# The samples' scores ahead of the prompt's four blocks in both cross-attentions

**Profile.** How to read it: one execution, slowest core, us unless ns; L and a number is a source line. 1 busy time by engine, 2 the same in 40 slices (tenths; PEclk the granted TensorE clock), 3 DMA queues, 4 the chain that set the end, 5 groups by cost and what they waited for, 6 DMA issues and landing times. The chain is left out here.

```text
span 3174.5 us, 44526 instructions
## 1 busy us (share of the span) xinstructions
PE 2564.2 (81%) x17937; PEld 1897.6 (60%) x17937; DVE 1857.0 (58%) x2161; ACT 958.3 (30%) x1339; POOL 179.1 (6%) x268
## 2 busy tenths in 40 slices
PE   5967887777867899997877777868569999999992
PEld 4755665276652688885666555744445665665662
DVE  4366785395331545435556654322459989989983
ACT  2102231001220100002221221200258878878861
POOL 1130000310100000000000000000100000000001
PEclk8977888757878899998989888879789999999995
DMA  4564223431505122122122112114279999999973
GB/s 149 139 190 168 87 99 108 133 116 54 212 0 199 67 107 107 72 83 107 57 107 110 57 73 90 54 53 186 71 275 384 388 377 387 385 380 387 386 284 87
DMA packets 156880, 537.70 MB, mean 169 GB/s; under 512 B 15787, under 2 KB 51543, under 8 KB 149057
## 3 DMA queue, kind: packets, MB, share of 16 engines
q1 hardware_dynamic: 122018, 439.46, 36.9%
q0 software_dynamic: 18528, 85.75, 8.0%
q10 hardware_dynamic: 16128, 9.64, 1.1%
HBM read 501.55 MB, written 45.80 MB: 172 GB/s over the span
## 5 line engine op out<-in xcount | busy, mean ns | idle before, releaser
L720 PE MATMUL scalar_unit<-arena,weight_parts 128*128 128x260 bf16 (+1 forms) x4032 | 481.8, 282 | 81.1 <-DVE arena L1807 67.3
L720 PEld LDWEIGHTS scalar_unit<-arena,weight_parts 128*128 128x128 f16 (+1 forms) x4032 | 400.1, 100 | 160.0 <-issue 45.7
L720 PE MATMUL vector_unit<-arena,weight_parts 128*128 128x260 bf16 (+1 forms) x3936 | 451.6, 277 | 40.2 <-DVEq L2216 18.6
L720 PEld LDWEIGHTS vector_unit<-arena,weight_parts 128*128 128x128 f16 (+1 forms) x3936 | 388.8, 99 | 98.2 <-DVEq L2216 18.7
L1282 PE MATMUL vector_unit<-weight_parts,arena 128*128 128x512 bf16 (+3 forms) x1536 | 318.9, 364 | 3.7 <-PE scalar_unit L1244 3.0
L1282 PEld LDWEIGHTS vector_unit<-weight_parts,arena 128*128 128x128 f16 (+1 forms) x1536 | 148.3, 98 | 150.7 <-issue 8.0
L2639 DVE SCALAR_TENSOR_TENSOR weight_parts<-stream_ring,weight_parts 128x2048 f16<-128x2048 f32 (+2 forms) x108 | 204.8, 1940 | 21.6 <-ACT weight_parts L1666 21.3
L2639 DVE SCALAR_TENSOR_TENSOR weight_parts<-arena,weight_parts 128x2048 f16<-128x2048 f32 (+2 forms) x106 | 196.5, 1896 | 27.4 <-ACT weight_parts L1666 27.4
L1756 DVE TENSOR_TENSOR weight_parts<-stream_ring,weight_parts 128x4096 bf16<-128x4096 f32 (+3 forms) x45 | 184.2, 4094 | 1.5
L1666 ACT ACTIVATE weight_parts<-stream_ring 128x2048 bf16<-128x2048 f32 (+2 forms) x108 | 170.6, 1631 | 10.6 <-PE scalar_unit L1282 10.1
L1325 ACT ACTIVATE squares<-residual 128x520 f32<-128x520 f32 x56 | 35.7, 637 | 457.3 <-DVEq L1818 402.3
(11 more groups left out here) (477 smaller groups left out, 3424.0 us busy)
## 6 DMA issues: line engine op xcount, KB each, us to landing
stream_ring<-in_expert_w_gu SPq DMA_DIRECT2D x80, 1024.0 KB, 9.6
arena<-in_expert_w_gu SPq DMA_DIRECT2D x80, 1024.0 KB, 9.3
arena<-in_expert_w_dn SPq DMA_DIRECT2D x64, 704.0 KB, 8.3
stream_ring<-in_expert_w_dn SPq DMA_DIRECT2D x64, 704.0 KB, 8.4
stream_ring<-in_mem_kv SPq DMA_DIRECT2D x16, 2048.0 KB, 7.7
stream_ring<-in_ffn_w_gu SPq DMA_DIRECT2D x11, 2048.0 KB, 7.9
stream_ring<-in_xattn_wkv SPq DMA_DIRECT2D x8, 2048.0 KB, 7.9
stream_ring<-in_w_in_odd SPq DMA_DIRECT2D x8, 2048.0 KB, 8.6
```

The costliest lines, as they stand in the source:

```text
L720: ins = mm(u[0:cols, a * 512:a * 512 + w], weight if i else weight.bitcast(F16), x.bitcast(F16) if j else x, start=(k == 0 and i + j == 0) ...
```

**Old kernel.**

| | us |
|---|---|
| median of three runs | 3177.26 |
| lowest, highest | 3173.38, 3179.24 |
| the profiled execution, its own time | 3176.19 |
| its span in the trace | 3174.5 |
| PE busy | 2564.2 (81%) |
| DVE busy | 1857.0 (58%) |
| ACT busy | 958.3 (30%) |

**Reference program.**

```python
def cross_attn(h, kv, wq, wo):
    B, T = h.shape[:2]
    q = (h @ wq).reshape(B, T, X_HEADS, X_HD) * (X_HD ** -0.5)
    s = jnp.einsum('bqhd,bmhd->bhqm', q, kv[:, :, 0].astype(q.dtype)).astype(jnp.float32)
    p = jax.nn.softmax(s, axis=-1).astype(q.dtype)
    o = jnp.einsum('bhqm,bmhd->bqhd', p, kv[:, :, 1].astype(q.dtype)).reshape(B, T, X_HEADS * X_HD)
    return o @ wo
```

**Change tried.** In `cross`, on each of the three engines, the part that makes the samples' scores (on VectorE also the padded queries, the maximum and the scaled probabilities, on ScalarE the exponentials) moves from behind the loop over the prompt's four blocks to ahead of it. The transposes of the samples' probabilities, the second padded tile and the samples' value products stay behind the loop. The order of the loads is not changed. The moved lines are the same on both sides; the removed ones are cut to their first and last lines here.

```diff
@@ TensorE
+            pe.wait_ge(sem("qxp_ready"), due("qxp_ready"))
+            pe.wait_ge(sem("vector_unit_free"), due("vector_unit_free"))
+            u = take_unit["vector"]()
+            for b in range(NB):
+                if b % 2 == 0:
+                    s, filled = next_slot("memkv")
+                    pe.wait_ge(sem(f"slot_ready{s}"), filled)
+                    mk = slot_view(s, 2, DC, MEM)
+                for c in range(DC):
+                    ins = mm(u[0:32, 0:MEM], QXP[:, b * DC + c, :], mk[:, b % 2, c, :], start=(b == 0 and c == 0),
+                             stop=(b == NB - 1 and c == DC - 1))
+                if b == NB - 1:
+                    ins.then_inc(sem("vector_unit_ready"), 1)
+                    pe.wait_ge(sem("vector_unit_ready"), due("vector_unit_free", 0))
+                    pe.sem_inc(sem(f"slot_free{s}"), 1)
+                elif b % 2:
+                    ins.then_inc(sem(f"slot_free{s}"), 1)
             scores(0)
             for qb in range(QB):
...
                 ins.then_inc(sem("vector_unit_ready"), 1)
-            pe.wait_ge(sem("qxp_ready"), due("qxp_ready"))
...
-                    ins.then_inc(sem(f"slot_free{s}"), 1)
             pe.wait_ge(sem("xs_probs"), due("xs_probs"))
@@ ScalarE
+            act.wait_ge(sem("xs_max"), due("xs_max"))
+            A(XS, XS, ACT.Exp, bias=small[0:32, 104:105], accum_out=small[0:32, 105:106]).then_inc(sem("xs_exp"), 1)
+            act.wait_ge(sem("xs_exp"), sent("xs_exp"))
             exp_scores(0)
             for qb in range(QB):
...
-            act.wait_ge(sem("xs_max"), due("xs_max"))
-            A(XS, XS, ACT.Exp, bias=small[0:32, 104:105], accum_out=small[0:32, 105:106]).then_inc(sem("xs_exp"), 1)
-            act.wait_ge(sem("xs_exp"), sent("xs_exp"))
@@ VectorE
+            V.memset(QXP[:, :, :], 0.0).then_inc(sem("vector_steps"), 1)
+            dve.wait_ge(sem("vector_steps"), sent("vector_steps"))
+            dve.wait_ge(sem("qx_ready"), due("qx_ready"))
+            for b in range(NB):
+                for h in range(4):
+                    ins = V.tensor_copy(QXP[:, b * DC + 2 * h:b * DC + 2 * h + 2, 4 * b + h], QX[:, 2 * h:2 * h + 2, S + b])
+                    ins.then_inc(sem("vector_steps"), 1)
+                    dve.wait_ge(sem("vector_steps"), sent("vector_steps"))
+            dve.sem_inc(sem("qxp_ready"), 1)
+            dve.wait_ge(sem("vector_unit_ready"), due("vector_unit_ready"))
+            u = next_unit()
+            V.tensor_copy(XS, u[0:32, 0:MEM]).then_inc(sem("vector_unit_free"), 1)
+            dve.wait_ge(sem("vector_unit_free"), sent("vector_unit_free"))
+            V.tensor_reduce(small[0:32, 104:105], XS, AX, ALU.max, negate=True).then_inc(sem("vector_steps"), 1)
+            dve.wait_ge(sem("vector_steps"), sent("vector_steps"))
+            dve.sem_inc(sem("xs_max"), 1)
+            dve.wait_ge(sem("xs_exp"), due("xs_exp"))
+            V.reciprocal(small[0:32, 105:106], small[0:32, 105:106]).then_inc(sem("vector_steps"), 1)
+            dve.wait_ge(sem("vector_steps"), sent("vector_steps"))
+            V.tensor_scalar(XS, XS, small[0:32, 105:106], None, ALU.mult).then_inc(sem("vector_steps"), 1)
+            dve.wait_ge(sem("vector_steps"), sent("vector_steps"))
+            dve.sem_inc(sem("xs_probs"), 1)
             shift_scores(0)
             for qb in range(QB):
...
-            V.memset(QXP[:, :, :], 0.0).then_inc(sem("vector_steps"), 1)
...
-            dve.sem_inc(sem("xs_probs"), 1)
             dve.wait_ge(sem("vector_unit_ready"), due("vector_unit_ready"))
             u = next_unit()
             V.memset(XST[:, :, :], 0.0).then_inc(sem("vector_steps"), 1)
```

More of the change, by code:

```diff
@@ L2231, in shift_scores @@
                 dve.wait_ge(sem("xmax"), sent("xmax"))
[L2233 to L2249, removed]
             V.memset(QXP[:, :, :], 0.0).then_inc(sem("vector_steps"), 1)
@@ L2271, in cross @@
             dve.sem_inc(sem("xs_probs"), 1)
+            shift_scores(0)
+            for qb in range(QB):
+                if qb + 1 < QB:
+                    shift_scores(qb + 1)
+                m = 132 + 8 * (qb % 2)
+                dve.wait_ge(sem("xexp"), due("xexp"))
+                V.reciprocal(small[:, m:m + 4], small[:, m:m + 4]).then_inc(sem("vector_steps"), 1)
+                dve.wait_ge(sem("vector_steps"), sent("vector_steps"))
+                V.tensor_tensor(XP[:, qb % 2], XP[:, qb % 2], small[:, m:m + 4].rearrange("p (a b) -> p a b", b=1).broadcast_to([P, 4, MEM]), ALU.mult).then_inc(sem("xprobs"), 1)
+                dve.wait_ge(sem("xprobs"), sent("xprobs"))
+                dve.wait_ge(sem("vector_unit_ready"), due("vector_unit_ready"))
+                u = next_unit()
+                got = u[:, :].rearrange("p (a b) -> p a b", a=8)
+                V.tensor_copy(AO[:, 0, :, qb * P:(qb + 1) * P], got).then_inc(sem("vector_steps"), 1)
+                dve.wait_ge(sem("vector_steps"), sent("vector_steps"))
+                V.tensor_tensor(AO[:, 1, :, qb * P:(qb + 1) * P].bitcast(F16), got, AO[:, 0, :, qb * P:(qb + 1) * P], ALU.subtract).then_inc(sem("vector_unit_free"), 1)
+                dve.wait_ge(sem("vector_unit_free"), sent("vector_unit_free"))
             dve.wait_ge(sem("vector_unit_ready"), due("vector_unit_ready"))
```

**Forecast.** The prediction took the chain handed between TensorE, VectorE and ScalarE as the bound in a cross-attention. Taking 15.8 us for three hidden pieces and 1 us for the clock off 3177.26 us, it gave 3160.5 us, range 3154 to 3167.

**Effect.** New time over old: 0.9944, so faster.

The changed kernel took 3158.20 us (median of five runs, 3154.96 to 3163.32), the kernel before 3177.26 us. The ratio is 0.9944 with a 95% interval of 0.9929 to 0.9958: 19 us less. The profiled execution took 3154.96 us. The work is the same; what shrank is idle time.

The account below looks back on a forecast made before the run.

Parts of the forecast that it names:

- Clearing hidden: Ahead of the prompt, clearing the padded queries runs on idle VectorE during the query projection, hiding 2.29 us per cross-attention.
- copies hidden except 3.6 us: Ahead of the prompt's first scores, the 32 query copies (6.47 us) are hidden for 2.9 us; 3.6 us stay.
- Softmax hidden: The samples' softmax, 2.70 us between scores and turned probabilities, runs while TensorE makes the prompt's first scores.
- Sum of the three: Clearing, query copies and samples' softmax leaving the chain: 7.9 us for a cross-attention, 15.8 us for both.
- The loads stay as they were.: In the cross-attentions, value loads come earlier but only two fit into the ring; no gain counted.
- The clock adds a little: Samples' scores, slowed about 2.2 of 32 us, may regain part behind the dense projection; 1 us counted for both cross-attentions.
- some 4 had been expected: Ahead of the prompt, the samples' scores follow the dense projection after a gap of only some 4 us.
- as had been feared: The value products, which then follow the sparse prompt, may lose as much clock as the scores get back.
- The feared way to lose: Clock falls ahead of the scores, stays half through scores, prompt and value products: over 10 us each, about 3184 us.

**Why the prediction was right.**

The measured outcome, 3158.2 against 3177.3 us, comes from small VectorE work for the samples that stood between large pieces of TensorE work and now stands beside them. In the traces the two cross-attentions are 19.9 us shorter, and 14.8 of these are that work: in each, 8.9 us of clearing and copying the samples' padded queries left the place behind the prompt and 3.9 us came back ahead of it, and 2.6 us of the samples' softmax went under the prompt's first scores. The strongest proof: with only the padded queries' clearing and copies moved ahead, and the samples' scores and softmax left behind the prompt, the kernel took 3154.4 us against 3179.9 us beside it. TensorE's wait of 11.46 us for those copies was gone in both cross-attentions, 22.9 us. The value loads under the prompt play no part: TensorE's wait for a load in the value products was 0.8 us before and 0.9 us after, and the loads came as before in the run that gained most.

- **Clearing hidden, 2.3 us for a cross-attention; copies hidden except 3.6 us.** Right, a little too high. The first products behind the transposes of the values start 3.9 us later, since the hand-over from ScalarE to the copies and on to TensorE costs another 0.3 us, and the stretch behind the prompt lost 8.9 us. Put back into the chain together with the softmax, the clearing delayed the scores by 2.2 us.
- **Softmax hidden, 2.7 us.** Right: the stretch from the scores to the value products shrank by 2.6 us, and put back together with the clearing the softmax cost 2.2 us of its own, between the last value eviction and the clearing for the turned probabilities.
- **Sum of the three, 15.8 us for both cross-attentions.** The chain's own terms, with 0.15 us of hand-over, came to 7.4 us each, 14.8 us. The other 5 of the 19.9 us in the traces come from the waits for loads (2.1), the prompt (2.6) and the value products (0.5), where the prediction counted nothing or, with 1 us for the clock, looked elsewhere. So it is in part luck that the forecast of 16.8 us less came as near as it did to the measured 19.1.
- **"The loads stay as they were."** This step failed in size. The samples' scores waited 2.0 and 2.2 us for their third and fourth 2 MB loads behind the prompt, and 1.0 us ahead of it: 2 us for both. In the kernel before, one of the two loads needed 9.0 us from its issue to the first product that uses it, instead of 7.9; the same split shows in the experiments (1.7 and 1.9 us of wait with the scores behind the prompt, 0.5 to 0.75 us with them ahead). Why a load is a microsecond slower there was not tried and stays open.
- **"The clock adds a little", 1 us.** The size was low and the place wrong. The scores did not get their clock back: the first two loads' products took 16.1 and 16.5 us after the change, 16.3 before, because TensorE stood idle for 5.3 us ahead of them (some 4 had been expected), and within this gap the granted clock fell from 1.00 to 0.50 and stayed there for the first 4 to 5 us of the scores. With the gap filled by products that are not used, the scores ran at 1.00 and took 28.7 us instead of 31.2 and 31.5. What gained instead was the prompt, by 1.2 and 1.4 us, with the granted clock at 0.78 and 0.75 instead of 0.76 and 0.73. The value products did not lose the same amount, as had been feared; they gained 0.1 and 0.4 us.

The prompt's gain is not to be credited to the change. In the kernels measured here the prompt's four blocks, with the same instructions, lasted 68.7 to 71.8 us and went with the granted clock, 0.78 to 0.71; when clearing and softmax were put back, they grew to 71.8 us in the second cross-attention, and when the gap was filled, to 71.7 us in the first. TensorE was at work for two thirds of these blocks, with a gap of 4.1 us ahead of each set of transposes, and the clock went up and down within them: in the kernel before, one set of eight transposes took 1.10 us at 1.00 and the next 1.97 us at 0.50. So putting back 8.8 us of work made the cross-attentions 12.3 us longer in the trace. That accounts for a part of the distance to the forecast, 3175.2 us against 3166: the traced execution took 3169.9 us, and why most executions of that run took some 5 us more is open. What decides in which blocks the clock falls was not isolated.

The Trainium skill, "TensorE: Matmul & The Clock Gate", Part 1, says that the clock has an idle level and a busy one, 1.2 and 2.4 GHz, and that how many matmuls run slowly at a start varies between runs of one kernel. The traces agree on the levels: 0.50 in the wait for the copies before the change, 1.00 in the later products of the scores. The starts varied within one execution: the first 64 products took 16.1 us in one cross-attention and 16.5 us in the other behind the same gap of 5.3 us, and 16.8 and 15.5 us behind the same gap of 7.45 us in the run with clearing and softmax put back. Starts of one kernel in several executions are not compared here, since each kernel has one trace.

The feared way to lose, the clock at half through scores, prompt and value products, did not come: the granted clock was back at 1.00 before the first 6 us of the scores were over.

**What to carry to other kernels.**

Where engines hand one chain to each other, list the small preparations that a large TensorE piece waits for, and ask which of them have their inputs early; moving the preparation alone can be worth as much as moving the large piece with it, in the traces here even more (27.1 against 19.9 us), because a preparation that is placed directly ahead of its user is still waited for (3.9 us here), while one with a whole stage in between cost 0.15 us. In a stage in which TensorE is often idle, count on its time to move by some per cent from one arrangement to the next with the granted clock, and read small gains from the edited stretch instead of from the whole.

**What the runs showed of the hardware.**

The 32 copies of two elements a partition took 6.50 us in a row, 0.20 us each; one of 128x1024 took 1.23 us. The Trainium skill, "VectorE: DVE Perf Modes", in the section on the TRN2 errata, says that operations that read SBUF pay a fixed cost per instruction, so that many small ones pay it each time. The trace agrees as far as it goes: 512 times as many elements took only six times as long, in this copy, which reads PSUM, and likewise in the prompt's scaling of 128x1024 probabilities, which reads SBUF (1.22 us).

In a gap of 5.3 us on TensorE behind 42 us of dense projection the granted clock fell from 1.00 to 0.50 (0.73 over the gap, and 0.73 over the next 8.2 us), and products whose results nobody needs, put into the gap, kept it at 1.00 at no cost in the start of the scores. The whole run, taken once, was no faster for it: 3159.2 us.

The prompt's four blocks, the same work in every kernel, took 68.7 us at a mean granted clock of 0.78 and 71.7 us at 0.71 within one execution; all of the difference is TensorE's busy time (45.0 and 48.1 us).
